# Ring weights and x laid out in DRAM as their on-chip buffers hold them: one load per buffer instead of one per row block

## The chip, the cores and the metric

The kernel runs on the 8 cores of one Trainium2 chip, each with its own copy of the weights. The metric is the device time of the slowest core in microseconds. Cores 0 to 3 hold one latent sequence of 2048 tokens each, cores 4 to 7 eight context sequences of 256 tokens each (2048 tokens too); every core runs the same program, and masks in `mpk` make the difference.

## The reference, cut to what matters

Two trunk layers; `D_MODEL` is 1024, the FFN is 2816 wide. Per layer a modulation vector comes from `silu(c) @ ada_w`, then four mixers on one input projection, merged by gates, an output projection, and a SwiGLU FFN.

```python
mod = silu(c) @ ada_w[l] + ada_b[l]                 # 1024 x 6144
h = rmsnorm(x, norm_mix_g) * (1 + sc_m) + sh_m
z = h @ w_in                                        # 1024 x 6912
y_a = silu(layernorm(conv31(a_val * sigmoid(a_gate)))) @ w_out_a
y_b = hgrn2(q, f_fw, f_bw, i_in, g_out) @ w_out_b   # both directions
y_c = (c_b * conv3(c_c * c_x)) @ w_out_c
y_d = pooled(d_in) @ pool_w * pool_scale
merged = sum(sigmoid(merge)[j] * y[j] for j in abcd)
x = x + g_m * (merged @ w_o)
h = rmsnorm(x, norm_ffn_g) * (1 + sc_f) + sh_f
gate, up = split(h @ ffn_w13)                       # 1024 x 5632
x = x + g_f * ((silu(gate) * up) @ ffn_w2)          # 2816 x 1024
```

After both layers a last RMSNorm gives y; the final scan states are written out as well. All inputs are float32.

## The kernel before, in words

Each core holds x feature-major in SBUF (`K.x`, 128 partitions x 4 groups x 8 blocks of 128 features x 512 tokens, float32), and the normalised `K.h` in bfloat16. Work runs over groups of 512 tokens. TensorE multiplies 128x128 weight blocks with 128x512 of `h`.

**The ring.** Weights come through four buffers `K.wp[0..3]`, 128 partitions x 4096 bfloat16 (1 MB each). `ring_order` (L235) is a list written by hand of 120 loads: which weights, which buffer, and after which event the buffer is free again. `pool_load` (L535) waits on GpSimd for that event of the buffer's last user and issues the load from GpSimd; the transfer turns float32 into bfloat16. `w_pieces` (L504) cuts a load into one to four transfers: a view `(kc p) n -> p kc n` of the weight in DRAM, so that each partition gets 8 (or 2, or 11) rows of 128 to 1024 columns. `mod`, `A`, `CCX`, `WO` are one transfer with 512 columns, `V`, `GD` and `F2` one with 256, `CBD` two with 256, `WAB` two with 1024; `BA` (forget gates, query, output gate of a pair of heads) four, `G` (merge gates of one block of 128 output features) three or four and `F1` (gate and up) two, all with 128 columns. L546 issues them all.

**Order on GpSimd.** `pool_program` (L1924): the constants `cbf`, four `mod` blocks, `BA` 0, `V`, `A`, `BA` 1 (each waits until its buffer is free; `A` waits for the matmuls of the last `mod` block, L750), then the squares of the first norm (L598), the steps of the mixers (`pool_step`, which issues the loads of later blocks), the gates (`pool_gates`, L1660, whose adds are L1679 and whose loads of `G` 2 to 7, `GD` and `WO` stand at fixed places among them), then `F1` and `F2`, each load when a buffer falls free. At the turn to layer 1 it issues `BA` 0, `V`, `BA` 1, `A` after its part of the next norm.

**Order on TensorE.** `pe_program` (L1094): the four `mod` blocks, the sums of the first norm (L616), steps -2 to 17 of the mixers (the first projection is `pe_F`, then `pe_V` with L794; all projections run through `pe_z`, L715), the gates (L981), `pe_wo` (L1045), the FFN (L715 for `F1`, L1087 for `F2`).

**x.** `sp_program` (L1973) loads x on SP's queue as 32 transfers of 128 rows of 512 tokens from `xT` (L1979), and once more during layer 0's gates (L2001), because mixer buffers overwrite x; in layer 1 x is stored to and read back from `xs` (L1984, L2004), a DRAM tensor in the layout of the buffer, with 16 KB a partition.

Of the kernel before, what the change touches and what calls it, by code (L numbers as in the profile page):

```python
# [10 lines left out]
D = 1024  # L11
NT = 2048
KC = 8
NG = 4
GT = 512
L = 2
# [107 lines left out]
def make_mpk(is_sample):  # L124
    p = Pack()
    rep = lambda v: np.broadcast_to(np.asarray(v, np.float32).reshape(1, -1), (128, np.asarray(v).size))
    s = 1.0 if is_sample else 0.0
    p.add("keep", rep([s]))
    p.add("fs", rep([s]))
    p.add("epsD", rep([EPS]))  # L130
    pos = np.arange(256)
    p.add("mCL", rep((pos != 0) * (1.0 - s)))
    p.add("mCR", rep((pos != 255) * (1.0 - s)))
    blk = np.arange(1, 32)
    p.add("FL", rep((blk % 4 != 0) * (1.0 - s)))
    blk0 = np.arange(0, 31)
    p.add("FR", rep((blk0 % 4 != 3) * (1.0 - s)))
    icp = np.zeros((128, 2, 256), np.float32)
    ics = np.zeros((128, 2, 32), np.float32)
    for ch in range(2):  # L140
        for half in range(2):
            w = (2, 4, 8, 16)[2 * ch + half]
            for Lseq, tab in ((256, icp), (32, ics)):
                t = np.arange(Lseq)
                lo = np.clip(t - w // 2, 0, Lseq)
                hi = np.clip(t + w - w // 2, 0, Lseq)
                tab[64 * half:64 * half + 64, ch, :] = (1.0 / (hi - lo).astype(np.float32))[None, :]
    p.add("icp", icp.reshape(128, 512) * (1.0 - s))
    p.add("ics", ics.reshape(128, 64) * s)
    p.add("rmask", rep((np.arange(512) % 32 != 0) * 1.0))  # L150
    sidx = np.arange(128)[:, None]
    tidx = np.arange(128)[None, :]
    same = (sidx // 32) == (tidx // 32)
    p.add("triF", (same & (sidx <= tidx)).astype(np.float32))
    p.add("triB", (same & (sidx >= tidx)).astype(np.float32))
    p.add("zfF", rep((np.arange(8) != 0) * 1.0))
    p.add("zfB", rep((np.arange(8) != 7) * 1.0))
    half = ((np.arange(128)[:, None] // 64) == np.arange(2)[None, :]).astype(np.float32)
    p.add("half", half)
    p.add("halfkeep", half * s)  # L160
    p.add("cmask", ((np.arange(128)[:, None] // 32) == np.arange(4)[None, :]).astype(np.float32))
    return p.build(), p.cols
# [97 lines left out]
    return out  # L260


class Ctx:
    pass

# [21 lines left out]
def write_program(table):  # L287
# [7 lines left out]
    def din(name, shape):  # L295
        return nc.dram_tensor(name, shape, F32, kind="ExternalInput").ap()

    K.xT_d = din("xT", [D, NT])
    K.cpk_d = din("cpk", [128, ncpk])
    K.mpk_d = din("mpk", [128, nmpk])  # L300
    K.cbf_d = din("cbf", [128, 384])
    K.s0_d = din("s0", [L, 2, 2, 128, 64])
    K.ada_w = din("ada_w", [L, D, 6 * D])
    K.w_in = din("w_in", [L, D, N_IN])
    K.w_oa = din("w_out_a", [L, 256, D])
    K.w_ob = din("w_out_b", [L, 256, D])
    K.w_oc = din("w_out_c", [L, 256, D])
    K.pool_w = din("pool_w", [L, 4, 64, 256])
    K.w_o = din("w_o", [L, D, D])
    K.w13 = din("ffn_w13", [L, D, 2 * DFF])  # L310
    K.w2 = din("ffn_w2", [L, DFF, D])
    K.yT_d = nc.dram_tensor("yT", [D, NT], F32, kind="ExternalOutput").ap()
    K.st_d = nc.dram_tensor("st", [8, L, 2, 2, 128, 64], F32, kind="ExternalOutput").ap()
    K.xs_d = nc.dram_tensor("xs", [NG, 128, KC * GT], F32, kind="Internal").ap()
# [182 lines left out]

def w_kc(dram2d, c0, ncols):  # L500
    return dram2d.rearrange("(kc p) n -> p kc n", p=128)[:, :, c0:c0 + ncols]


def w_pieces(K, key):  # L504
    what = key[0]
    if what == "mod":
        return [w_kc(K.ada_w[key[1]], key[2] * 512, 512)], 512
    if what == "BA":
        return [w_kc(K.w_in[key[1]], OFF[n] + key[2] * 128, 128) for n in ("f_fw", "f_bw", "q", "g")], 128
    if what == "V":  # L510
        return [w_kc(K.w_in[key[1]], OFF["i"], 256)], 256
    if what == "A":
        return [w_kc(K.w_in[key[1]], 0, 512)], 512
    if what == "CCX":
        return [w_kc(K.w_in[key[1]], OFF["c_c"], 512)], 512
    if what == "CBD":
        return [w_kc(K.w_in[key[1]], OFF[n], 256) for n in ("c_b", "d")], 256
    if what == "G":
        js = (0, 2, 1) if key[2] < 2 else (0, 2, 1, 3)
        return [w_kc(K.w_in[key[1]], OFF["merge"] + j * 1024 + key[2] * 128, 128) for j in js], 128  # L520
    if what == "GD":
        return [w_kc(K.w_in[key[1]], OFF["merge"] + 3 * 1024, 256)], 256
    if what == "WAB":
        return [w.rearrange("(kc p) n -> p kc n", p=128) for w in (K.w_oa[key[1]], K.w_ob[key[1]])], 1024
    if what == "WO":
        return [w_kc(K.w_o[key[1]], key[2] * 512, 512)], 512
    if what == "F1":
        j = key[2] * 11 + key[3]
        return [w_kc(K.w13[key[1]], j * 128, 128), w_kc(K.w13[key[1]], DFF + j * 128, 128)], 128
    w2 = K.w2  # L530
    return [bass.AP(w2.tensor, w2[key[1], key[2] * 1408:key[2] * 1408 + 1, key[3] * 256:key[3] * 256 + 1].offset,
                    [[D, 128], [128 * D, 11], [1, 256]])], 256


def pool_load(K, key):  # L535
    gp, S = K.gp, K.S
    i = K.turn[key]
    slot = K.order[i][1]
    before = [o for o in K.order[:i] if o[1] == slot]
    if before:  # L540
        gp.wait_ge(S[before[-1][2]], before[-1][3])
    pieces, n = w_pieces(K, key)
    o = 0
    for src in pieces:
        w = int(np.prod(src.shape[1:]))
        gp.e.dma_start(out=K.wp[slot][:, o:o + w].rearrange("p (a b) -> p a b", b=n), in_=src).then_inc(*S[f"w{slot}"].up(key))  # L546
        o += w


def weights(K, key):  # L550
# [1422 lines left out]
def sp_program(K):  # L1973
    sp, S = K.sp, K.S
    sp.e.dma_start(out=K.cpk[:], in_=K.cpk_d).then_inc(*S["cpk"].up(0))
    sp.e.dma_start(out=K.mpk[:], in_=K.mpk_d).then_inc(*S["mpk"].up(0))
    for g in range(NG):
        for kc in range(KC):
            sp.e.dma_start(out=K.x[:, g, kc, :], in_=K.xT_d[kc * 128:(kc + 1) * 128, GS[g]]).then_inc(*S[f"xld{g}"].up(0))  # L1979
    for l in range(L):  # L1980
        if l:
            for g in range(NG):
                sp.wait_ge(S["x_ff"], (l - 1, 1, KC - 1, g))
                sp.e.dma_start(out=K.xs_d[g], in_=K.x[:, g].rearrange("p a b -> p (a b)")).then_inc(*S[f"xst{g}"].up(l))  # L1984
        x_free(K, sp, l, 0)
        for dr in range(2):
            for p in range(2):
                sp.e.dma_start(out=K.s0t[:, dr * 2 + p, :], in_=K.s0_d[l, dr, p]).then_inc(*S["s0"].up(l))
        for U in range(2 * NJ):
            J, u = divmod(U, 2)  # L1990
            p, dr, g = JOBS[J]
            sp.wait_ge(S["stb"], (l, J, u))
            sp.e.dma_start(out=K.st_d[g * 2 + seg_of(J, u), l, dr, p], in_=K.stb[U % 4][:]).then_inc(*S[f"stst{U % 4}"].up((l, U)))
        for g in range(NG):
            if g < 2:
                sp.wait_ge(S["ud"], (l, 1))
            else:
                sp.wait_ge(S["gadd"], (l, KC - 1, 3, 3))
            if l == 0:
                for kc in range(KC):  # L2000
                    sp.e.dma_start(out=K.x[:, g, kc, :], in_=K.xT_d[kc * 128:(kc + 1) * 128, GS[g]]).then_inc(*S[f"xrl{g}"].up(l))  # L2001
            else:
                sp.wait_ge(S[f"xst{g}"], l)
                sp.e.dma_start(out=K.x[:, g].rearrange("p a b -> p (a b)"), in_=K.xs_d[g]).then_inc(*S[f"xrl{g}"].up(l))  # L2004
    for g in range(NG):
        for kc in range(KC):
            i = g * KC + kc
            sp.wait_ge(S["nt"], (("o",), g, kc))
            sp.e.dma_start(out=K.yT_d[kc * 128:(kc + 1) * 128, GS[g]], in_=K.yb[i % NY][:]).then_inc(*S[f"y{i % NY}"].up(i))
    for i in range(NG * KC - NY, NG * KC):  # L2010
        sp.wait_ge(S[f"y{i % NY}"], i)
    for q in range(4):
        sp.wait_ge(S[f"stst{q}"], (L - 1, 28 + q))
# [2 lines left out]
_NC_CACHE = {}  # L2016


def make_in_maps(inp):
    x_prompt = np.asarray(inp["x_prompt"], np.float32)  # L2020
    x_sample = np.asarray(inp["x_sample"], np.float32)
# [3 lines left out]
    cbf = make_cbf()  # L2025
    mpk_s, _ = make_mpk(True)
    mpk_p, _ = make_mpk(False)
    wnames = ["ada_w", "w_in", "w_out_a", "w_out_b", "w_out_c", "pool_w", "w_o", "ffn_w13", "ffn_w2"]
    weights = {n: np.ascontiguousarray(np.asarray(inp[n], np.float32)) for n in wnames}
    in_maps = []  # L2030
    for core in range(8):
        if core < 4:
# [4 lines left out]
        else:  # L2037
# [1 line left out]
            cvec = c_ctx  # L2039
            s0 = np.zeros((L, 2, 2, 128, 64), np.float32)  # L2040
            mpk = mpk_p
        m = {"xT": np.ascontiguousarray(xt.T), "cpk": make_cpk(inp, cvec), "mpk": mpk, "cbf": cbf,
             "s0": np.ascontiguousarray(s0)}
        m.update(weights)
        in_maps.append(m)
# [14 lines left out]
```

## Time and profile before

| What | Value |
|---|---|
| Times of the runs | 3078.28, 2923.88, 3074.99 us (median 3074.99) |
| The profiled execution's own time | 2927.02 us |
| Its span on the slowest core (core 7) | 2925.9 us |
| TensorE matmuls busy | 2387.7 us (82%) |
| VectorE busy | 1436.4 us (49%) |
| GpSimd busy | 1168.7 us (40%) |
| ScalarE busy | 903.1 us (31%) |
| Queue of GpSimd's transfers (q0) | 237296 packets, 95.80 MB written, 27.9% of 16 engines |
| Queue of SP's transfers (q1) | 25632 packets, 45.47 MB, 4.9% |
| HBM read | 218.15 MB |

Busy shares are means over stages with different limits; the chain of work that ended last tells which wait counted where. Bytes of a queue are counted as written, so a load that turns float32 into bfloat16 reads twice its figure. A wait for several things is put down to the one that came last.

### The profile page before, as it was taken

How to read it: one execution, taken by the hardware profiler on the slowest of the kernel's cores; microseconds unless marked ns; L12 is line 12 of the kernel's file. 1: busy time of each engine (PE TensorE's matmuls, PEld its weight loads, DVE VectorE, ACT ScalarE, POOL GpSimd, SP SyncE). 2: the span in 40 equal slices, each digit the busy share in tenths (PEclk: the TensorE clock that was granted, in tenths of full speed). 3: DMA queues.
4: the chain of work that ended last, by engine and by line, in shares of the span. 5: the costliest groups of instructions: out<-in, count | busy, mean ns of one | idle time of the engine just before them, and what ended most of it. 6: DMA issues, size and time to landing. Idle time of an engine off the chain costs nothing.

```text
span 2925.9 us, 36008 instructions; the slowest of 8 cores (2915.1 to 2925.9 us)
## 1 busy us (share of the span) xinstructions
PE 2387.7 (82%) x12024; PEld 1055.8 (36%) x12024; DVE 1436.4 (49%) x1738; ACT 903.1 (31%) x1303; POOL 1168.7 (40%) x1109
## 2 busy tenths in 40 slices
PE   0476776668799999999977766666879999999998
PEld 0132332223344444444434323322334443444443
DVE  0367787656833531221245778756683345122125
ACT  0463555332222231001126445443322224100111
POOL 1574555425854431101147555451585544101111
PEclk9888787789999999999988889777999999999999
DMA  9311122223542345433343111321433233332433
GB/s 199 43 17 17 18 46 32 31 37 32 89 40 31 72 57 67 53 31 37 69 109 39 25 18 19 58 32 22 47 52 64 30 87 30 37 47 30 43 40 115
DMA packets 263108, 143.57 MB, mean 49 GB/s; under 512 B 183696, under 2 KB 247952, under 8 KB 261904
## 3 DMA queue, kind: packets, MB, share of 16 engines
q0 software_dynamic: 237296, 95.80, 27.9%
q1 hardware_dynamic: 25632, 45.47, 4.9%
q8 instruction: 101, 1.65, 0.2%
q14 instruction: 79, 0.65, 0.1%
HBM read 218.15 MB, written 18.87 MB: 81 GB/s over the span
## 4 chain that ended last, share of the span: by engine, by line
PE 59%; DVE 20%; issue 9%; ACT 6%; POOL 2%; DMA 2%; another core or an unknown queue 1%; DVEq 1%; ACTq 0%; POOLq 0%
PE ps L715 38%; PE ps L1087 10%; DVE acc L1427 7%; PE ps L1045 3%; PE ps L1027 2%; DMA wp<-ada_w 1%; DVE sg_t L1530 1%; DVE wk L1611 1%; PE ps L616 1%; DVE ntmp L694 1%; DVE PT L1526 1%; DVE St L1393 1%; DVEq L54 1%; ACT Sbd L1131 1%
## 5 line engine op out<-in xcount | busy, mean ns | idle before, releaser
L715 PE MATMUL ps<-h,wp 128*128 128x512 bf16 x6272 | 1505.8, 396 | 279.3 <-DVE uc_out L1483 46.5
L715 PEld LDWEIGHTS ps<-h,wp 128*128 128x128 bf16 x6272 | 616.0, 101 | 1082.8 <-issue 438.6
L1754 DVE TENSOR_TENSOR act<-ps,sil 128x512 bf16<-128x512 f32 x176 | 121.3, 691 | 484.0 <-PE ps L715 474.8
L546 POOL DMA_DIRECT2D wp<-ffn_w x104 | 94.4, 913 | 629.2 <-PE ps L715 487.3
L1087 PE MATMUL ps<-act,wp 128*128 128x512 bf16 x1408 | 305.5, 379 | 4.1 <-DVE act L1754 4.1
L1350 ACT ACTIVATE sil<-ps 128x512 f32<-128x512 f32 x176 | 104.7, 597 | 644.4 <-PE ps L715 644.4
L1338 ACT ACTIVATE sg<-ps 128x512 f32<-128x512 f32 x256 | 153.0, 598 | 450.1 <-PE ps L715 318.5
L1427 DVE SCALAR_TENSOR_TENSOR acc<-upad,cpk_sb,acc 128x512 f32<-128x512 f32 x240 | 252.2, 1051 | 22.8 <-DVE acc L1427 1.4
L1699 DVE SCALAR_TENSOR_TENSOR x<-ps,mod,x 128x512 f32<-128x512 f32 x192 | 144.1, 750 | 241.9 <-PE ps L1087 194.5
L1131 ACT ACTIVATE Sbd<-St 64x448 bf16<-64x448 f32 x128 | 130.2, 1018 | 335.3 <-DVE St L1393 333.7
L1087 PEld LDWEIGHTS ps<-act,wp 128*128 128x128 bf16 x1408 | 137.5, 98 | 171.1 <-issue 5.9
L1679 POOL TENSOR_TENSOR mt<-mt,pr 128x512 f32<-128x512 f32 x96 | 138.2, 1440 | 145.0 <-DVE pr L1654 144.2
L1654 DVE TENSOR_TENSOR pr<-ps,sg 128x512 f32<-128x512 f32 x128 | 88.2, 689 | 141.3 <-ACT sg L1338 81.7
L1895 POOL TENSOR_TENSOR decx<-e,mpk_sb 128x512 f32<-128x512 f32 x64 | 106.8, 1669 | 109.5 <-DVE St L1393 109.5
L1779 POOL TENSOR_TENSOR vm<-v_tm,mpk_sb 128x512 bf16<-128x512 bf16 x128 | 147.9, 1188 | 0.4
L598 POOL TENSOR_TENSOR sq<-x 128x512 bf16<-128x512 f32 x80 | 91.9, 1168 | 134.7 <-DVE x L1699 84.6
L1793 POOL TENSOR_TENSOR Skb<-St,mpk_sb 128x128 bf16<-128x128 f32 x64 | 56.3, 880 | 194.7 <-DVE St L1393 194.7
L694 DVE TENSOR_TENSOR ntmp<-x,rstd 128x512 f32<-128x512 f32 x128 | 93.2, 763 | 48.9 <-ACT rstd L650 42.1
L1045 PE MATMUL ps<-merged,wp 128*128 128x512 bf16 x512 | 111.8, 379 | 2.9 <-DVE pr L1656 2.9
L546 POOL DMA_DIRECT2D wp<-w_in x88 | 78.2, 907 | 65.3 <-PE ps L750 65.3
L903 PE MATMUL ps<-uhi,dgh 128*128 128x512 bf16 x248 | 102.5, 413 | 0.0
L904 PE MATMUL ps<-ulo,dgh 128*128 128x512 bf16 x248 | 101.6, 410 | 0.0
(169 smaller groups left out, 2600.2 us busy)
## 6 DMA issues: line engine op xcount, KB each, us to landing
wp<-ada_w POOLq DMA_DIRECT2D x24, 1024.0 KB, 8.9
wp<-ffn_w POOLq DMA_DIRECT2D x88, 256.0 KB, 5.1
wp<-w_in POOLq DMA_DIRECT2D x76, 256.0 KB, 6.6
x<-xT SPq DMA_DIRECT2D x64, 256.0 KB, 13.3
wp<-ffn_w POOLq DMA_DIRECT2D x16, 704.0 KB, 7.3
xs<-x SPq DMA_DIRECT2D x4, 2048.0 KB, 6.3
x<-xs SPq DMA_DIRECT2D x4, 2048.0 KB, 12.2
yT<-yb SPq DMA_DIRECT2D x32, 256.0 KB, 2.5
```

What stands on the lines that cost most here:

```text
L546: gp.e.dma_start(out=K.wp[slot][:, o:o + w].rearrange("p (a b) -> p a b", b=n), in_=src).then_inc(*S[f"w{slot}"].up(key))
L694: dve.e.tensor_tensor(out=K.tmp[i % NTMP][:], in0=K.x[:, g, kc, :], in1=K.rstd[g % 2][:], op=ALU.mult).then_inc(*S["nt"].up((tag, g, kc)))
L715: i = K.pe.e.matmul(K.ps[bank][:], lhsT=wt[:, off + kc * step:off + kc * step + 128], rhs=K.h[:, kc, GS[g]], start=(kc == 0), stop=(kc == ...
L1045: i = pe.e.matmul(K.ps[u % 4][:], lhsT=wt[:, o:o + 128], rhs=K.merged[:, m, GS[g]], start=(m == 0), stop=(m == KC - 1))
L1087: i = pe.e.matmul(K.ps[u % 4][:], lhsT=wt[:, o:o + 128], rhs=K.ffa[:, jj, GS[g]], start=(jj == 0), stop=(jj == 10))
L1131: act.e.activation(out=K.Sbd[u][hp, c0:c0 + 7, hp], in_=apx(K.St[u][hp, c0:c0 + 1], [[1, 7], [8, 64]]), func=AF.Copy).then_inc(*S["sbf"].u ...
L1338: act.e.activation(out=K.sg[n % 2][:], in_=K.ps[2 * (n % 3) + 1][:], func=AF.Sigmoid).then_inc(*S["sg"].up((l, m, g, j)))
L1427: dve.e.scalar_tensor_tensor(out=accv, in0=K.upad[:, :, k:k + 64], scalar=cp(K, f"caw{l}", k, 1), in1=accv, op0=ALU.mult, op1=ALU.add).the ...
L1679: gp.e.tensor_tensor(out=acc_out, in0=acc, in1=pr, op=ALU.add).then_inc(*S["gadd"].up((l, m, g, j)))
L1699: dve.e.scalar_tensor_tensor(out=K.x[:, g, n, :], in0=K.ps[u % 4][:], scalar=K.mod[:, l, c0 + n:c0 + n + 1], in1=K.x[:, g, n, :], op0=ALU. ...
L1754: dve.e.tensor_tensor(out=K.ffa[:, jj, GS[g]], in0=K.ps[2 * (u % 2) + 1][:], in1=K.sil[u % 2][:], op=ALU.mult).then_inc(*S["fact"].up((l, ...
L1779: gp.e.tensor_tensor(out=K.vm[J % 2][:, ti].rearrange("p h (v c) -> p (h v) c", c=4), in0=apx(K.v_tm[:, g * 4 + ti, p * 128:p * 128 + 1], ...
```

## The change

The host lays all ring weights into one flat DRAM tensor `wt`: for each load of `ring_order` a block of 128 rows, one for each partition, in the order in which the buffer holds it (`weight_parts`, `weight_places`, `lay_weights`). `pool_load` then issues one transfer for each load, with rows of up to 16 KB of float32 (`V`, `GD` and `F1` have 8 KB, `F2` 11 KB, the three-part `G` 12 KB). x lies in DRAM as `[4, 128, 4096]`, so each group of x is one transfer with rows of 16 KB, at the start and at layer 0's reload. `ring_order`, its buffers and its waits stay as they are, and so do `w_out_c` and `pool_w`. One more column (`ctx`) is put into the pack of masks; nothing in the change reads it.

```diff
+    p.add("ctx", rep([1.0 - s]))
...
+def weight_parts(key):
+
+    what, l = key[0], key[1]
+    if what == "mod":
+        return [("ada_w", l, 0, KC, key[2] * 512, 512)]
+    if what == "BA":
+        return [("w_in", l, 0, KC, OFF[n] + key[2] * 128, 128) for n in ("f_fw", "f_bw", "q", "g")]
+    if what == "V":
+        return [("w_in", l, 0, KC, OFF["i"], 256)]
+    if what == "A":
+        return [("w_in", l, 0, KC, 0, 512)]
+    if what == "CCX":
+        return [("w_in", l, 0, KC, OFF["c_c"], 512)]
+    if what == "CBD":
+        return [("w_in", l, 0, KC, OFF[n], 256) for n in ("c_b", "d")]
+    if what == "G":
+        return [("w_in", l, 0, KC, OFF["merge"] + j * 1024 + key[2] * 128, 128) for j in ((0, 2, 1) if key[2] < 2 else (0, 2, 1, 3))]
+    if what == "GD":
+        return [("w_in", l, 0, KC, OFF["merge"] + 3 * 1024, 256)]
+    if what == "WAB":
+        return [(n, l, 0, 2, 0, 1024) for n in ("w_out_a", "w_out_b")]
+    if what == "WO":
+        return [("w_o", l, 0, KC, key[2] * 512, 512)]
+    if what == "F1":
+        j = key[2] * 11 + key[3]
+        return [("ffn_w13", l, 0, KC, c, 128) for c in (j * 128, DFF + j * 128)]
+    return [("ffn_w2", l, key[2] * 1408, 11, key[3] * 256, 256)]
+
+
+def weight_places():
+
+    at, n = {}, 0
+    for key, _, _, _ in ring_order():
+        w = sum(p[3] * p[5] for p in weight_parts(key))
+        at[key] = (n, w)
+        n += 128 * w
+    return at, n
...
-    K.xT_d = din("xT", [D, NT])
+    K.xT_d = din("xT", [NG, 128, KC * GT])
     K.cpk_d = din("cpk", [128, ncpk])
     K.mpk_d = din("mpk", [128, nmpk])
     K.cbf_d = din("cbf", [128, 384])
     K.s0_d = din("s0", [L, 2, 2, 128, 64])
-    K.ada_w = din("ada_w", [L, D, 6 * D])
-    K.w_in = din("w_in", [L, D, N_IN])
-    K.w_oa = din("w_out_a", [L, 256, D])
-    K.w_ob = din("w_out_b", [L, 256, D])
+    K.wt_at, nwt = weight_places()
+    K.wt_d = din("wt", [nwt])
...
-def w_pieces(K, key):
-    what = key[0]
-    if what == "mod":
-        return [w_kc(K.ada_w[key[1]], key[2] * 512, 512)], 512
...
-    pieces, n = w_pieces(K, key)
-    o = 0
-    for src in pieces:
-        w = int(np.prod(src.shape[1:]))
-        gp.e.dma_start(out=K.wp[slot][:, o:o + w].rearrange("p (a b) -> p a b", b=n), in_=src).then_inc(*S[f"w{slot}"].up(key))
-        o += w
+    o, n = K.wt_at[key]
+    gp.e.dma_start(out=K.wp[slot][:, 0:n], in_=bass.AP(K.wt_d.tensor, o, [[n, 128], [1, n]])).then_inc(*S[f"w{slot}"].up(key))
...
-        for kc in range(KC):
-            sp.e.dma_start(out=K.x[:, g, kc, :], in_=K.xT_d[kc * 128:(kc + 1) * 128, GS[g]]).then_inc(*S[f"xld{g}"].up(0))
+        sp.e.dma_start(out=K.x[:, g].rearrange("p a b -> p (a b)"), in_=K.xT_d[g]).then_inc(*S[f"xld{g}"].up(0))
...
-                for kc in range(KC):
-                    sp.e.dma_start(out=K.x[:, g, kc, :], in_=K.xT_d[kc * 128:(kc + 1) * 128, GS[g]]).then_inc(*S[f"xrl{g}"].up(l))
+                sp.e.dma_start(out=K.x[:, g].rearrange("p a b -> p (a b)"), in_=K.xT_d[g]).then_inc(*S[f"xrl{g}"].up(l))
...
+def lay_weights(inp):
+
+    at, n = weight_places()
+    wt = np.empty(n, np.float32)
+    for key, (o, w) in at.items():
+        blocks = [np.asarray(inp[name], np.float32)[l, r0:r0 + kc * 128, c0:c0 + nc].reshape(kc, 128, nc).transpose(1, 0, 2).reshape(128, kc * nc)
+                  for name, l, r0, kc, c0, nc in weight_parts(key)]
+        wt[o:o + 128 * w] = np.concatenate(blocks, axis=1).reshape(-1)
+    return wt
...
+        xq = xt.T.reshape(KC, 128, NG, GT).transpose(2, 1, 0, 3).reshape(NG, 128, KC * GT)
+        m = {"xT": np.ascontiguousarray(xq), "cpk": make_cpk(inp, cvec), "mpk": mpk, "cbf": cbf,
```

## Rows read from the trace of the kernel before

**Rows 1.** The page: the chain that ended last, its share by engine.
```profile
PE 59%; DVE 20%; issue 9%; ACT 6%; POOL 2%; DMA 2%; another core or an unknown queue 1%; DVEq 1%; ACTq 0%; POOLq 0%
```

**Rows 2.** Waits: engine, line, waited for; us in total, times, longest.
```profile
POOL wp L546 <- PE ps L715: 553.1, 46, 14.9
...
PE ps L750 <- DMA wp<-ada_w: 71.0, 4, 29.2
...
PE ps L715 <- DMA wp<-w_in: 21.6, 1, 21.6
```

**Rows 3.** The chain in order of time: start us, us, engine, line.
```profile
3.19 41.12 DMA wp<-ada_w
...
77.21 2.64 POOL wp L546 x3
...
734.89 3.04 POOL wp L546 x4
...
1277.36 152.12 PE ps L715 x704
...
1523.74 15.09 DMA wp<-w_in
```

**Rows 4.** Timeline of the start: start us, us, engine, line, operation, [idle before, releaser].
```profile
1.96 53.72 SPq L1979 DMA_DIRECT2D x<-xT  x32
...
73.95 0.99 PE L750 MATMUL ps<-cs_bf,wp 128*128 128x1 bf16 x32 [15.53 <-DMA wp<-ada_w]
...
75.48 4.37 POOL L546 DMA_DIRECT2D wp<-w_in  x5 [28.61 <-PE ps L750]
79.83 4.06 POOL L598 TENSOR_TENSOR sq<-x 128x512 bf16<-128x512 f32 x4
...
94.94 3.20 PE L715 MATMUL ps<-h,wp 128*128 128x512 bf16 x8 [10.03 <-POOL h L639]
```

**Rows 5.** DMA queues from 2 to 74 us: packets, MB written, share.
```profile
q0 software_dynamic: 7360, 5.14, 54.1%
q1 hardware_dynamic: 4863, 9.49, 52.8%
```

**Rows 6.** Stretches: from:to, us, busy by engine, then granted clock, DMA share, GB/s written.
```profile
207.50:208.00 0.50, 0.50 (x9) 0.30 (x9) 0.40 (x2) 0.50 (x3) 0.50 (x2) 1.00 1.25 209
...
796.00:798.00 2.00, 2.00 (x10) 0.69 (x8) 0.69 (x1) 0.44 (x2) 1.05 (x2) 1.00 1.04 397
...
974.00:998.00 24.00, 24.00 (x113) 10.88 (x112) 10.35 (x15) 5.27 (x8) 9.69 (x11) 1.00 1.09 216
...
1522.00:1524.00 2.00, 0.00 (x0) 0.00 (x0) 0.00 (x0) 0.00 (x0) 2.00 (x4) 0.50 0.53 46
...
1524.00:1534.00 10.00, 0.58 (x2) 0.29 (x3) 0.00 (x0) 0.00 (x0) 5.03 (x6) 0.50 1.35 124
...
2193.00:2195.00 2.00, 2.00 (x11) 0.94 (x10) 0.60 (x2) 0.60 (x1) 1.27 (x1) 1.00 1.03 442
...
2376.00:2396.50 20.50, 20.50 (x97) 9.27 (x95) 9.70 (x13) 1.89 (x3) 7.33 (x8) 1.00 1.08 257
2392.00:2394.00 2.00, 2.00 (x11) 0.90 (x10) 1.02 (x2) 0.00 (x0) 0.00 (x0) 1.00 1.82 181
```

**Rows 7.** Two lines of GpSimd's issues: ns min/median/max, first and last start.
```profile
L546 POOL DMA_DIRECT2D wp<-w_in x88: 873/903/961, 30.8 to 2274.7; - x88
...
L1926 POOL DMA_DIRECT2D cbf_sb<-cbf x1: 741/741/741, 1.6 to 1.6; - x1
```

**Rows 8.** Timeline of VectorE in the gates of layer 0.
```profile
741.97 0.75 DVE L1656 SCALAR_TENSOR_TENSOR pr<-ps,cpk_sb,sg 128x512 f32<-128x512 f32 x1 [1.36 <-POOL merged L1679]
```

**Rows 9.** Timeline at the turn from layer 0 to layer 1.
```profile
1520.20 8.83 POOL L546 DMA_DIRECT2D wp<-w_in  x10
1533.42 3.57 PE L715 MATMUL ps<-h,wp 128*128 128x512 bf16 x8 [21.63 <-DMA wp<-w_in]
...
1538.96 6.53 PE L794 MATMUL ps<-wp,h 128*128 128x256 bf16 x32 [1.97 <-DMA wp<-w_in]
...
1550.97 1.58 POOL L639 TENSOR_SCALAR h<-ntmp,am,mod 128x512 bf16<-128x512 f32 x1 [21.94 <-DVE ntmp L694]
```

More of the change, by code:

```diff
@@ L302, in write_program @@
     K.s0_d = din("s0", [L, 2, 2, 128, 64])
-    K.ada_w = din("ada_w", [L, D, 6 * D])
-    K.w_in = din("w_in", [L, D, N_IN])
-    K.w_oa = din("w_out_a", [L, 256, D])
-    K.w_ob = din("w_out_b", [L, 256, D])
+    K.wt_at, nwt = weight_places()
+    K.wt_d = din("wt", [nwt])
     K.w_oc = din("w_out_c", [L, 256, D])
     K.pool_w = din("pool_w", [L, 4, 64, 256])
-    K.w_o = din("w_o", [L, D, D])
-    K.w13 = din("ffn_w13", [L, D, 2 * DFF])
-    K.w2 = din("ffn_w2", [L, DFF, D])
     K.yT_d = nc.dram_tensor("yT", [D, NT], F32, kind="ExternalOutput").ap()
@@ L494, in by_dir @@
     return a if dr == 0 else backward(a)
-def w_kc(dram2d, c0, ncols):
-    return dram2d.rearrange("(kc p) n -> p kc n", p=128)[:, :, c0:c0 + ncols]
-def w_pieces(K, key):
-    what = key[0]
-    if what == "mod":
-        return [w_kc(K.ada_w[key[1]], key[2] * 512, 512)], 512
[L508 to L532, printed above, removed]
 def pool_load(K, key):
@@ L2027, in make_in_maps @@
     mpk_p, _ = make_mpk(False)
-    wnames = ["ada_w", "w_in", "w_out_a", "w_out_b", "w_out_c", "pool_w", "w_o", "ffn_w13", "ffn_w2"]
-    weights = {n: np.ascontiguousarray(np.asarray(inp[n], np.float32)) for n in wnames}
+    weights = {n: np.ascontiguousarray(np.asarray(inp[n], np.float32)) for n in ("w_out_c", "pool_w")}
+    weights["wt"] = lay_weights(inp)
     in_maps = []
@@ L2041, in make_in_maps @@
             mpk = mpk_p
-        m = {"xT": np.ascontiguousarray(xt.T), "cpk": make_cpk(inp, cvec), "mpk": mpk, "cbf": cbf,
+        xq = xt.T.reshape(KC, 128, NG, GT).transpose(2, 1, 0, 3).reshape(NG, 128, KC * GT)
+        m = {"xT": np.ascontiguousarray(xq), "cpk": make_cpk(inp, cvec), "mpk": mpk, "cbf": cbf,
              "s0": np.ascontiguousarray(s0)}
```

## The prediction, with its working

> **What bounds the kernel now.** I read the shares of the chain first [rows 1]: 59% of the span is TensorE's, 20% VectorE's, and DMA has 2%. A change that touches only transfers can win little beyond that 2% and the issue time that GpSimd spends on transfers. The waits then say where TensorE waited for a load [rows 2]: 71.0 us in four waits on `wp<-ada_w`, 21.6 us in one wait on `wp<-w_in`. A further wait for a load of 1.97 us follows that one [rows 9], and that is all; every other load of the ring arrives before it is wanted. The chain in order of time [rows 3] puts the first sum at the very start, the second at the turn from layer 0 to layer 1 (1523.74 us), and shows one more thing, four load issues of GpSimd on the chain at 734.89 us (the same piece stands again at 2137.40 us, in layer 1). Inside the FFN the chain is one unbroken piece of 704 matmuls, 152.12 us, and GpSimd waits for TensorE to free a buffer there (553.1 us over 46 waits [rows 2]), so the loads of `F1` and `F2` lie wholly under matmuls.
>
> The start in detail [rows 4]: SP issues the 32 transfers of x from 1.96 us on and takes 53.72 us for it; TensorE gets the last of the four `mod` blocks at 73.95 us; GpSimd, which had to wait for that block's matmuls, issues five loads for 4.37 us, then squares x for 4.06 us, and the first projection (`pe_F`) starts at 94.94 us. From 2 to 74 us the queues moved 9.49 MB of x and constants (q1) and 5.14 MB into the ring (q0), counted as written; the ring's loads turn f32 into bf16, so they read twice that. Read were 9.49 + 2 x 5.14 = 19.8 MB in 72 us, or 275 GB/s [rows 5].
>
> **What a wider row is worth.** The code gives the rows: `mod`, `A`, `WO` and x are read in rows of 2 KB, `BA`, `G`, `F1` in rows of 512 B, and x's second copy `xs` in rows of 16 KB. The stretches [rows 6], in bytes read: a lone `mod` block 2 x 209 = 418 GB/s, x from `xT` 397, x from `xs` 442, four `F1` loads (512 B rows, the only kind in flight) 2 x 181 = 362. With several streams in flight it is less: `BA`, `V`, `A` of layer 1 together ran at 2 x 124 = 248. One pair compares row sizes in the same place: the second half of x beside four `F1` loads (4.2 + 2 x 1.05 = 6.3 MB read) took 24 us in layer 0, with 2 KB rows, and 20.5 us in layer 1, with 16 KB rows: 262 against 307 GB/s, a factor of 1.17, although only x's rows differed. So rows matter in company, and hardly when a load is alone.
>
> **The change, part by part.**
>
> *Start.* Before the last `mod` block is whole, x (8.39 MB), four `mod` blocks (8.39), and the constants (1.36) have to be read: 18.1 MB. Both queues keep their share, since rows stay equal on both (2 KB each before, 16 KB each after); and as all of it must come anyway, another share would not move the end. At 275 x 1.17 = 322 GB/s that takes 56 us; at 430, between the lone 418 and 442, 42 us. I take 350, nearer the first, as here both streams get wide rows and not one alone: 52 us, plus 2 us to the first packet, plus 3 us for stragglers (19.8 - 18.1 = 1.7 MB of later loads had already passed the last `mod` block, 6 us at 275; I halve it). The block lands at 57 instead of 73.9: **17 us**. Bounds: 0 (the rate stays) and 73.9 - 44 = 30.
> The Trainium skill, DMA: Bandwidth & Descriptors, table Specifications, asks for only 512 B a transfer for line rate, and every row before the change has that; by this rule the sum of the start is only what follows under issues. The stretch with 512 B rows at 362 agrees, the one at 248 does not. The Trainium skill gives in that same table 358 GB/s as a core's share of HBM; by that the 18.1 MB are an estimate of 51 us, near my 52.
>
> *Issues on GpSimd.* One load issue is 903 ns in the median, and one with 128 rows 741 [rows 7]. Of the ring's 224 issues 120 remain (the loads in `ring_order`). Only those on the chain count. At the start five become two: 4.37 - 2 x 0.88 = **2.6 us**. In the gates (L1666) four become one at 734.89 and at 2137.40, 2.7 us less on GpSimd each time; VectorE had waited 1.36 us for GpSimd's next sum [rows 8] and is itself busy between, so **1.4 us twice**, 2.7 twice at most, 0 at least. Elsewhere the saving is hidden: in the FFN by GpSimd's wait for a buffer, at the turn by 21.94 us in which GpSimd then waits for VectorE [rows 9]. The changed instruction itself could cost 0.74 to 0.94; with one in place of two to four it makes no loss.
>
> *Turn of the layers.* GpSimd issues ten loads from 1520.20 on; TensorE has the first (`BA`, four pieces, 2.1 MB read) at 1533.42 after 21.63 us of waiting, and waits 1.97 us again for `V` [rows 9]. The first packets come near 1523 (stretch 1522 to 1524, half busy [rows 6]). After: one issue, first packets again near 1523, 2.1 MB at 350 = 6 us, so 1529; `V` follows 3 us later, before TensorE's 3.57 us with `BA` are over, so the second wait goes too. 4.4 + 2.0 would be 6.4; I take **5** for stragglers as above. Bounds: at 248 GB/s 1531.5, so 2; at 430, 7.5. The granted clock stood at 0.50 there, the lower of TensorE's two levels (1.2 GHz), while TensorE had nothing to do; it is idle for some 16 us still, so I count no gain from the clock.
>
> *No cost:* SP's x reloads (L2001) hide behind the gates (no wait on them appears); SP's 32 issues become four, and behind them in SP's order stands only the load of `s0t`, which waits for the first norm (`x_free`) anyway. `pool_wc` is not touched. The new column of `mpk` adds 512 B. Nothing gains a wait: each load keeps its buffer's wait.
>
> Sum: 17 + 2.6 + 5 + 2 x 1.4 = 27.4 us. The profiled execution took 2927.0 (span 2925.9 and 1.1 around it): 2927.0 - 27.4 = 2899.6, so **2900**. The three runs shown go from 2923.88 to 3078.28 with a median of 3074.99; the profiled one lies with the lowest, and my time is for an execution like it.
>
> **The rivals.**
> 1. *Forecast*: wide rows lift the rate in company. Chance 0.58, 2890 to 2912.
> 2. *Rows were wide enough* (the rate at the start is set by the bytes that all cores ask for at once): only issues are saved, 2.6 + 2.8, and about 2 at the turn. 2927 - 7 = 2920. For it: 397 with 2 KB rows against 442 with 16 KB when x is alone. Against: the factor 1.17. Chance 0.20. The rule of the Trainium skill (DMA: Bandwidth & Descriptors, Specifications, 512 B) would lead here.
> 3. *Lone rate everywhere*: 30 + 2.6 + 7.5 + 5.4 = 45, 2882. For it: a `mod` block alone has 418 even with 2 KB rows. Against: at the start two queues share, all cores start at once, and 307 was the most that a mixed stretch showed. Chance 0.10.
> 4. *Slower*: a 16 KB row that is converted on the way flows worse than small ones. An engine then has 8 rows of a load instead of 64 to overlap; no converted row above 2 KB is in this trace. Place: the start. At 200 GB/s the 18.1 MB take 91 us, the block lands 22 us late, and with the issues saved (5.4) and nothing gained at the turn it is 2927 + 22 - 5 = 2944. It decides below 18.1 / (73.9 + 5.4 - 5) = 244 GB/s, and it costs 2% (59 us) only below about 137. Against: `xs`, 16 KB rows without conversion, is the fastest stretch of all. The FFN would stay hidden: an `F1` block of 1 MB has 64 of the 704 matmuls before it, 152.12 x 64 / 704 = 13.8 us, which 76 GB/s would meet. Chance 0.12.
>
> **How the numbers follow.** Rival 1 fills 2890 to 2912; the range reaches to 2882 for rival 3 and to 2924 for rival 2 with the 3 us between the profiled run and the lowest. That leaves out rival 4 and half of 3, with tails of 1 and 2, some 2 in 10. A measurement of this kernel tells about 2% (59 us) from no change. More than that can come only in rival 3 with a gain I did not see (0.05); slower by it only in rival 4 at a very low rate (0.03); within it 0.92.
>
> **What would show it.** In the changed profile: q0 and q1 of the first 55 us at some 350 GB/s read (rival 2: 275, rival 4: under 244); the last L750 wait over at about 57 us and the first L715 at 75; two issues, not five, ahead of the squares; the wait before L715 at the turn near 17 us instead of 21.63 and none before the L794 behind it; one issue at the gates of m = 3 and VectorE's wait of 1.36 us gone; the 152 us FFN piece unchanged. The forecast is wrong if the last `mod` block lands after 67 us or before 48, or if the FFN piece gets a gap.

## The result, and the profile after

The changed kernel takes 0.9893 of the time before, with a 95% interval of 0.9862 to 0.9923; its runs have a median of 2899.87 us, and the profiled execution took 2897.43 us (2927.02 before), with a span of 2896.3 us on its slowest core, core 2. Some executions of either kernel are 1 to 11% longer on some of their cores, so stages are taken from undisturbed executions and cores (for `again` below, whose execution took 2926.71 us, from cores 0 to 3). The shortest executions of the two kernels, 2921.51 and 2897.43 us, are 24.1 us apart, a ratio of 0.9918. The profiled execution of the kernel before, from which the prediction subtracts and from which the stages come, took 5.5 us more than its shortest.

Where the time went is best seen by stages. I took for each core the first start of the lines that begin a stage (last `mod` block, first projection, first gate, first `pe_wo`, first `F2`, and so on in layer 1) from the view of one line's instructions, and the median over the cores; the medians of differences don't add up exactly, and there is one profiled execution of each kernel. The stages won add up to 28.8 us, more than the 24.1 between the shortest executions; which stage holds the difference is not known.

| Stage, us | before | after | won |
|---|---|---|---|
| start, to the matmuls of the last `mod` block | 71.00 | 61.45 | 9.6 |
| from there to the first projection | 20.10 | 16.80 | 3.3 |
| mixers, layer 0 | 573.05 | 570.15 | 2.9 |
| gates, layer 0 | 304.10 | 302.90 | 1.2 |
| first `pe_wo` to first `F2`, layer 0 | 228.30 | 227.30 | 1.0 |
| `F2` of one half to the end of the FFN, layer 0 | 311.25 | 311.30 | 0 |
| turn: FFN's last matmul to the next projection | 21.20 | 18.60 | 2.6 |
| from there to `V` (L794) | 4.90 | 3.30 | 1.6 |
| mixers, layer 1 | 529.10 | 524.95 | 4.2 |
| gates, layer 1 | 304.10 | 302.85 | 1.3 |
| first `pe_wo` to first `F2`, layer 1 | 225.30 | 224.20 | 1.1 |
| to the last matmul of the FFN, layer 1 | 311.30 | 311.30 | 0 |

The chain of the changed kernel, as [rows 1]:

```profile
PE 58%; DVE 21%; issue 10%; ACT 6%; POOL 2%; DMA 2%; DVEq 1%; another core or an unknown queue 1%; ACTq 0%; POOLq 0%
```

Its waits, as [rows 2] (engine, line, waited for; us in total, times, longest): the start's wait for loads fell from 71.0 to 57.9, the turn's from 21.6 to 18.5, and the second wait at the turn is gone.

```profile
POOL wp L543 <- PE ps L711: 597.3, 46, 14.8
...
PE ps L746 <- DMA wp<-wt: 57.9, 4, 28.6
...
PE ps L711 <- DMA wp<-wt: 18.5, 1, 18.5
```

The timeline of the start and of the turn, as [rows 4] and [rows 9]. SP has issued x within 3.13 us; the last `mod` block is there at 60.88 instead of 73.95 (slowest cores), two issues stand ahead of the squares, and the first projection starts at 78.56 instead of 94.94. At the turn TensorE has `BA` 10.04 us after GpSimd's first issue instead of 13.22, and `V` follows without a wait.

```profile
1.96 3.13 SPq L1974 DMA_DIRECT2D x<-xT  x4
...
60.88 0.99 PE L746 MATMUL ps<-cs_bf,wp 128*128 128x1 bf16 x32 [6.26 <-DMA wp<-wt]
...
62.42 1.05 POOL L543 DMA_DIRECT2D wp<-wt  x2 [19.19 <-PE ps L746]
63.48 4.03 POOL L594 TENSOR_TENSOR sq<-x 128x512 bf16<-128x512 f32 x4
...
78.56 3.57 PE L711 MATMUL ps<-h,wp 128*128 128x512 bf16 x8 [10.03 <-POOL h L635]
...
1503.33 2.19 POOL L543 DMA_DIRECT2D wp<-wt  x4
1513.37 3.52 PE L711 MATMUL ps<-h,wp 128*128 128x512 bf16 x8 [18.45 <-DMA wp<-wt]
1516.72 1.91 PE L790 MATMUL ps<-wp,h 128*128 128x256 bf16 x16
```

The queues of the changed kernel from 2 to 60.9 us (packets, MB written, share), as [rows 5]:

```profile
q1 hardware_dynamic: 864, 9.55, 53.2%
q0 software_dynamic: 777, 4.76, 47.3%
```

Read were 9.55 + 2 x 4.76 = 19.1 MB in 58.9 us, 324 GB/s, where the kernel before had 275. GpSimd's issues (page: busy us, mean ns), as [rows 7], and VectorE in the gates, as [rows 8]: an issue takes 553 ns, and the wait of 1.36 us for GpSimd is gone from VectorE's line.

```profile
L543 POOL DMA_DIRECT2D wp<-wt x120 | 66.2, 553 | 805.2 <-PE ps L711 597.3
```

```profile
722.52 0.74 DVE L1652 SCALAR_TENSOR_TENSOR pr<-ps,cpk_sb,sg 128x512 f32<-128x512 f32 x1
```

### The profile page after: what moved, and what is told of

Read it like the earlier page. It is cut to its first block, busy times and chain, and to the rows that moved or that the text cites. A ratio compares the mean times of both kernels' runs of the same rounds, so it can differ in the third digit from the quotient of the medians.

```text
span 2896.3 us, 35631 instructions; the slowest of 8 cores (2890.9 to 2896.3 us)
## 1 busy us (share of the span) xinstructions
PE 2368.0 (82%) x11807; PEld 1054.8 (36%) x12024; DVE 1428.3 (49%) x1738; ACT 902.7 (31%) x1303; POOL 1040.7 (36%) x1005
## 4 chain that ended last, share of the span: by engine, by line
PE 58%; DVE 21%; issue 10%; ACT 6%; POOL 2%; DMA 2%; DVEq 1%; another core or an unknown queue 1%; ACTq 0%; POOLq 0%
PE ps L711 38%; PE ps L1083 10%; DVE acc L1423 7%; PE ps L1041 3%; PE ps L1023 2%; DMA wp<-wt 2%; DVE sg_t L1526 2%; DVE wk L1607 1%; PE ps L612 1%; DVE ntmp L690 1%; DVE St L1389 1%; DVE PT L1522 1%; DVEq L54 1%; DVE em_t L1538 1%
## 5 line engine op out<-in xcount | busy, mean ns | idle before, releaser
L543 POOL DMA_DIRECT2D wp<-wt x120 | 66.2, 553 | 805.2 <-PE ps L711 597.3
L901 PE MATMUL ps<-uhi,dgl 128*128 128x512 bf16 x248 | 101.2, 408 | 0.0
## 6 DMA issues: line engine op xcount, KB each, us to landing
x<-xT SPq DMA_DIRECT2D x8, 2048.0 KB, 19.1
x<-xs SPq DMA_DIRECT2D x4, 2048.0 KB, 13.1
```

## The experiments

The theory to begin with was that of the prediction: in the start many streams flow at once, and wider rows let more through; the rest is GpSimd's issue time. Rivals were that rows had been wide enough and something else of the new layout counts, and that the mixers, which had won 2.9 and 4.2 us that nobody had counted on, gained from less traffic. All stage times of the experiments stand here, as in the table above; "to proj." is from the last `mod` block to the first projection, "head" the stretch from `pe_wo` to `F2` in layer 0, "turn" goes to the next projection and "V" from there to L794 in layer 1.

```
               start  to proj.  mixers 0  gates 0   head    turn     V    mixers 1
before         71.00    20.10    573.05    304.10  228.30   21.20   4.90   529.10
after          61.45    16.80    570.15    302.90  227.30   18.60   3.30   524.95
x_only         62.60    20.10    572.95    304.10  228.30   22.10   3.80   528.60
w_only         41.75    38.70    571.00    302.85  227.30   18.75   3.35   525.25
pieces         61.15    18.90    572.70    302.90  227.20   19.25   4.35   528.40
narrow         63.60    18.40    573.95    302.90  227.25   22.80   3.35   527.55
dense_narrow   63.70    18.35    573.60    302.80  227.30   23.20   3.40   527.10
x_pad          62.05    20.20    574.05    304.10  228.30   21.65   4.40   528.95
x_late         42.95    16.80    572.10    302.80  227.30   18.65   3.35   524.90
late_early     43.85    16.80    571.95    302.85  227.30   10.85   7.25   525.80
issue_pad      61.40    20.85    566.75    303.70  228.60   18.80   3.35   519.95
pad_multi      61.40    20.50    573.75    303.60  228.50   19.30   3.30   526.35
pad_single     61.10    17.60    565.45    302.90  227.25   19.05   3.35   519.20
again          61.95    16.80    573.10    302.80  227.30   18.55   3.35   524.05
```

**x alone (x_only).** The kernel before with

```diff
-        for kc in range(KC):
-            sp.e.dma_start(out=K.x[:, g, kc, :], in_=K.xT_d[kc * 128:(kc + 1) * 128, GS[g]]).then_inc(*S[f"xld{g}"].up(0))
+        sp.e.dma_start(out=K.x[:, g].rearrange("p a b -> p (a b)"), in_=K.xT_d[g]).then_inc(*S[f"xld{g}"].up(0))
```

(x is declared, laid out and loaded again later as in the change.)

> The kernel before with x alone laid out in rows of 16 KB; the weights and their issues stay as they were. Theory 1 (the start is set by the rate at which 18.1 MB flow, and each stream's row width counts): the last mod block lands at about 66 us (median over cores; 71.0 before, 61.5 with both), GpSimd still issues five loads there, the mixers and gates keep their old times; about 2921 us against 2927. Theory 2 (only issues count, rows are wide enough): 71 us and 2927. Theory 3 (the narrower stream loses its turns to the wider one, since the engines alternate between the queues packet by packet): x lands early, the mod blocks late, the last of them still at 66 to 71.

0.9978 (0.9967 to 0.9989), 2916.47 us. The queues from 15 to 25 us:

```profile
q1 hardware_dynamic: 212, 2.98, 86.5%
q0 software_dynamic: 212, 0.21, 14.1%
```

Both queues got the same number of packets, 212 each, and a packet is a row: so x (16 KB) took 2.98 MB, the `mod` blocks (2 KB read) 0.42. After x was through, the ring's loads ran alone, still in rows of 2 KB, at 336 GB/s read (from 45 to 55 us):

```profile
q0 software_dynamic: 1669, 1.68, 116.0%
```

The block landed at 62.6, nearly as early as with both parts. So x's layout alone gives almost the whole gain of the start to the last block, 8.4 of 9.6 us.

**Weights alone (w_only).** The changed kernel with x as before (the same lines back).

> The changed kernel with x in rows of 2 KB again, 32 transfers. Theory 1: the last mod block at about 66 us, all that GpSimd's issues gave stays: about 2904. Theory 2: as the changed kernel, 2898. Theory 3 (turns by packet): the mod blocks with 16 KB rows take most of the bandwidth beside x's 2 KB rows, so the last of them lands far earlier, about 35 to 45 us, x later, and the kernel is faster than the changed one, about 2880 unless x's first group or the later groups are then late.

0.9931 (0.9911 to 0.9950), 2902.43 us. Here the ring has the wide rows and x starves; the timeline shows the last block at 41.94 on the slowest core, and the squares waiting for x until 66:

```profile
41.94 0.99 PE L746 MATMUL ps<-cs_bf,wp 128*128 128x1 bf16 x32 [6.66 <-DMA wp<-wt]
...
65.97 1.67 ACT L592 ACTIVATE sq<-x 128x512 bf16<-128x512 f32 x3 [51.51 <-DMA x<-xT]
```

The third theory's turns by packet are what happened; its early time did not come, as x's first group was late. And when x was alone in its old layout, from 75 to 85 us, it ran at only 267 GB/s, although the ring's rows of the same 2 KB had run alone at 336:

```profile
q1 hardware_dynamic: 1468, 2.67, 97.5%
```

That made the step between rows a suspect, rather than their width.

**Only the step between x's rows (x_pad).** The kernel before with

```diff
-    K.xT_d = din("xT", [D, NT])
+    K.xT_d = din("xT", [D, NT + 512])
```

and a host that pads each row with zeros, so that the step between rows is 10 KB and not 8 KB.

> The kernel before with x's rows in DRAM 10 KB apart instead of 8 KB; rows are still 2 KB wide, transfers and issues unchanged. In w_only x alone, in 2 KB rows 8 KB apart, ran at only 267 GB/s at the end of the start, while mod rows of 2 KB, 24 KB apart, ran alone at 336 in x_only. If the step of 8 KB, a power of two, is what slows x, the last mod block lands at about 63 us instead of 71 and the time is about 2918; if the width does, 71 us and 2923.

**Narrow rows out of one stretch (narrow, dense_narrow).** `narrow`: one transfer for each load, blocks stored as (block, partition, column); `dense_narrow`: the same, and x as (group, block, partition, column) in 32 transfers.

```diff
-    gp.e.dma_start(out=K.wp[slot][:, 0:n], in_=bass.AP(K.wt_d.tensor, o, [[n, 128], [1, n]])).then_inc(*S[f"w{slot}"].up(key))
+    b = weight_parts(key)[0][5]
+    gp.e.dma_start(out=K.wp[slot][:, 0:n].rearrange("p (a b) -> p a b", b=b),
+                   in_=bass.AP(K.wt_d.tensor, o, [[b, 128], [128 * b, n // b], [1, b]])).then_inc(*S[f"w{slot}"].up(key))
...
```

> One transfer for each load, but the blocks in DRAM in the order block, partition, column, so the rows are as narrow as before (512 B to 4 KB) though all of a load lies in one stretch of memory; x keeps its 16 KB rows. Theory 1 (row width is what counts in the start, and an issue with more rows costs GpSimd more): the last mod block at about 66 us as in x_only, an issue at about 0.9 us, two of them ahead of the squares: about 2913. Rival (it is the one stretch of memory, or the number of transfers, not the row): 61 us and 2898 as the changed kernel.

> Both streams in narrow rows (x and mod blocks 2 KB, the rest 512 B up), but every transfer out of one dense stretch of memory; x in 32 transfers as before, the ring with one transfer for each load. If the row's width set the slow start of the kernel before, the last mod block is at about 71 us again. If it was the spread of the rows over memory (steps of 8 KB in x, 24 and 27 KB in the weights), it stays at 62 to 64 as in narrow. The ring's issues cost as in narrow either way; about 2921 or 2912.

`narrow`: 0.9964 (0.9950 to 0.9978), 2912.79 us. The profiled executions of `x_pad` and `dense_narrow` took 2916.31 and 2913.63 us, with 2921.17 to 2923.21 for the kernel before beside them. Their queues from 15 to 55 us, first the kernel before, then `x_pad`, `dense_narrow` and the changed kernel:

```profile
q1 hardware_dynamic: 3037, 5.53, 53.5%
q0 software_dynamic: 3042, 3.07, 53.2%
```

```profile
q0 software_dynamic: 3317, 3.35, 57.8%
q1 hardware_dynamic: 3317, 6.04, 51.2%
```

```profile
q0 software_dynamic: 3265, 3.29, 58.7%
q1 hardware_dynamic: 3267, 5.95, 49.6%
```

```profile
q0 software_dynamic: 494, 3.60, 52.3%
q1 hardware_dynamic: 451, 6.39, 49.5%
```

Read in those 40 us (q1 + 2 x q0): 292, 319, 313 and 340 GB/s on these slowest cores, and 296, 319, 318 and 340 in the median over the cores. Rows of 2 KB in both streams, with nothing changed but 8 KB to 10 KB between x's rows, bring the block to 62.05 (61.1 to 63.4 on the eight cores, 68.8 to 74.8 before); 16 KB rows bring it to 61.45, dense rows of 2 KB to 63.70. So of the 9.6 us of the start 9.0 are the step of x's rows, and width gives 0.6 to 2.3. In the rate, width has about half of the gain (319 to 340, after 296 to 319 for the step); that half goes to x, whose last group lands at 57.0 us (median over the cores) in the changed kernel and at 64.0 in `x_pad`, and hardly to the block. The run times say less than the stage: `x_pad` lies 5 to 7 us under the kernel before, not 9.

At the turn `narrow` and `dense_narrow` say the opposite: with rows of 512 B the projection comes 22.80 and 23.20 us after the FFN, though each load is one transfer out of one stretch, against 18.60 with 16 KB. About 1 us of this is the issue: the one transfer of `BA` with its 4096 rows takes GpSimd 1.75 us, and its first packet starts 2.7 us after the issue begins (1.8 in the changed kernel, medians over the cores). From that packet to the projection it is 10.8 us in `narrow`, 10.7 in the kernel before and 8.0 in the changed one.

**Wide rows, as many transfers as before (pieces).**

```diff
+    k = max(2, len(weight_parts(key)))
+    w = n // k
+    for i in range(k):
+        gp.e.dma_start(out=K.wp[slot][:, i * w:(i + 1) * w], in_=bass.AP(K.wt_d.tensor, o + i * w, [[n, 128], [1, w]])).then_inc(*S[f"w{slot}"].up(key))
...
```

> The changed layout, but each load cut into as many transfers as before, and at least two (rows of 2 to 8 KB out of one block), so GpSimd's issue time is about that of before while rows stay wide. Theory 1: the last mod block at 61 to 63 us as in the changed kernel, but six issues instead of two ahead of the squares (2 us lost), the 7 us won in the two mixer stages and the 2.4 us in the gates gone: about 2910. Rival (the mixers gained because there is less DMA traffic, not because of issues): mixers keep their gain, about 2903.

0.9948 (0.9924 to 0.9971), 2907.42 us. The turn has 19.25 us with pieces of 4 KB rows: there it is mainly the row of 512 B that costs, and the count of transfers little. The mixers lost what they had won (572.70, 528.40). The gates kept theirs, which I had not expected; the lines of GpSimd's issues in `pieces` and `narrow` (count, busy us, mean ns) show why:

```profile
L546 POOL DMA_DIRECT2D wp<-wt x276 | 149.1, 552 | 771.8 <-PE ps L714 570.4 <-PE ps L1086 145.8 <-PE ps L749 52.6
```

```profile
L544 POOL DMA_DIRECT2D wp<-wt x120 | 137.8, 1150 | 773.4 <-PE ps L713 570.5 <-PE ps L1085 145.2 <-PE ps L748 57.3
```

Four issues of 552 ns are 2.2 us, not the 3.55 of before, and one with narrow rows has a mean of 1150: what an issue costs goes with the rows that it describes, and in both runs the gates take 302.90 us as in the changed kernel.

**GpSimd's issue time without the transfers (issue_pad, pad_multi, pad_single).** Behind each load GpSimd fills a tile of 128x32 several times, each waiting for the last.

```diff
+    for j in range((2, 6, 10, 14)[len(weight_parts(key)) - 1]):
+        if K.idles:
+            gp.wait_ge(S["idle"], K.idles)
+        K.idles += 1
+        gp.e.memset(K.idle[:], 0.0).then_inc(*S["idle"].up(K.idles))
...
```

`pad_multi` has (0, 6, 10, 14), `pad_single` (2, 0, 0, 0).

> The changed kernel, where GpSimd fills a small idle tile behind each load, so often that a load takes about the GpSimd time that its one to four issues took before; no transfer is added. If the 3.8 and 3.3 us that the mixers won (first projection to first gate, layer 0 and 1), and the 3.3 us between the last mod block and the first projection, are GpSimd's issue time, they go, while the last mod block stays at 61.5 us and the turn at 18 to 19 us: about 2909. If it was the traffic (fewer transfers and packets), the mixers keep their gain: about 2902.

> As issue_pad, but GpSimd's idle work stands only behind loads that were two to four transfers before (BA, CBD, G, WAB, F1), not behind mod, V, A, WO, F2. issue_pad lost the start's share of the issues (first projection at 82.2 us against 78.3) and the head of the FFN (1.3 us), but its mixers took 567 and 523 us (layer 0 and 1; 574 and 533 before, 570 and 528 in the changed kernel) instead of losing their gain. If the mixers' gain comes from the multiple issues there (CBD, G), they go back to 573 and 531 here. If GpSimd's time does not set the mixers' time, they stay at 570 and 528.

> As issue_pad, but the idle work (0.4 us) only behind loads that were one transfer before (mod, V, A, CCX, GD, WO, F2). If a later GpSimd behind each mod load is what makes the mixers faster than in the changed kernel, they take about 565 and 521 us here, and the start is as in the changed kernel, with 0.4 us more: about 2887. If not, 570 and 528, and 2898.

`issue_pad`: 0.9910 (0.9892 to 0.9927), 2896.07 us; `pad_multi` 2909.97 and `pad_single` 2887.48, one profiled execution each, beside 2922.54. The pauses as the timeline has them, behind `A` and behind `BA` ahead of the squares:

```profile
64.38 0.39 POOL L551 MEMSET idle<- 128x32 f32 x2
...
65.61 3.30 POOL L551 MEMSET idle<- 128x32 f32 x14
```

In `issue_pad` they take back what had been put down to issues: 16.80 to 20.85 us ahead of the first projection (20.10 before the change), 302.90 to 303.70 in the gates (two thirds of their gain), 227.30 to 228.60 in the head. That part is shown. In the mixers they do not: `issue_pad` makes them faster, 566.75 and 519.95, so that neither of its two expected times came. `pad_multi` takes them to 573.75 and 526.35, which decides for neither of its expectations; `pad_single` to 565.45 and 519.20, as expected. A pause of 0.39 us of GpSimd behind each load that had been one transfer (in the mixers eight `mod` blocks and `CCX`) goes with mixers that are some 5 us faster in each layer. So the mixers' time does not go with the sum of GpSimd's work. That it goes with when this work comes beside other engines' is a guess: no run here tells which instruction meets which.

**The changed kernel again (again).** The same program.

> The changed kernel once more, as a control on how far the stage times of one profile repeat: mixers 570 and 528 us within 1 us, last mod block at 61 to 62, turn 18 to 19, if they are the kernel's; differences of 2 us and more would mean that the stage differences between the kernels are no more than such scatter.

Its stages are those of cores 0 to 3. All stages repeat within 0.9 us but one: the mixers of layer 0 have 573.10, as before the change (571.05 on the same four cores in the first profile). So their 2.9 us are within what one profile scatters; the 4.2 us of layer 1 came again (524.05).

**Later groups of x after the third block (x_late).** The changed kernel with

```diff
+        if g == 1:
+            sp.wait_ge(S["modmm"], (0, 2))
         sp.e.dma_start(out=K.x[:, g].rearrange("p a b -> p (a b)"), in_=K.xT_d[g]).then_inc(*S[f"xld{g}"].up(0))
```

> The changed kernel with one wait more: SP issues groups 1 to 3 of x only after the matmuls of the third mod block. If the start is limited by the bytes read until the last mod block is whole, at the 335 GB/s that the changed kernel and its parts showed, then 11.9 MB instead of 18.1 MB are needed: the last mod block at about 41 us instead of 61, the first projection at about 59 instead of 78, and the later groups of x still arrive in time: about 2879 against 2898. If the ring's own queue sets the pace, the block stays at about 61 and the time at 2898.

0.9858 (0.9829 to 0.9887), 2880.92 us. The slowest core's last block:

```profile
43.40 0.99 PE L746 MATMUL ps<-cs_bf,wp 128*128 128x1 bf16 x32 [6.55 <-DMA wp<-wt]
```

11.9 MB at 335 had said 41; 42.95 came, and the 18.5 us reached the first projection whole. So the start is limited by the bytes that have to come first, and a new order of them was worth 18.5 us to the last block, where the new layout was worth 9.6.

**BA and V earlier at the turn (late_early).** `x_late` and, in `pool_quarters`,

```diff
+        if g == NG - 1 and tag[-1] == "m":
+            for key in (("BA", tag[0], 0), ("V", tag[0])):
+                pool_load(K, key)
         pool_squares(K, tag, g)
...
```

The same two loads are taken out behind `pool_quarters`.

> x_late, and GpSimd issues layer 1's first BA and V loads ahead of its last squares of the norm between the layers instead of after them. TensorE's wait at the turn, 18.5 us in the changed kernel, was for the BA load, issued 8 us after the FFN's last matmul; its buffer falls free about 15 us before that matmul. If the wait is only the late issue, it falls to under 3 us and the time is about 15 us below x_late's, 2864; if the first projection then waits for something else of the norm (its group 3, the gates' signals), about 5 us are won, 2874.

0.9852 (0.9830 to 0.9874), 2880.48 us: hardly faster than `x_late`, a miss. The issue came only 1.7 us ahead of the start of the FFN's last matmul (8.8 us behind it in `x_late`, on every core), since GpSimd first has an affine that waits for VectorE, and TensorE had the load 12.65 us after the issue began:

```profile
1472.94 1.07 POOL L635 TENSOR_SCALAR h<-ntmp,am,mod 128x512 bf16<-128x512 f32 x1 [5.35 <-DVE ntmp L690]
1473.96 1.13 POOL L543 DMA_DIRECT2D wp<-wt  x2
...
1486.61 3.57 PE L711 MATMUL ps<-h,wp 128*128 128x512 bf16 x8 [10.55 <-DMA wp<-wt]
...
1494.46 5.29 PE L790 MATMUL ps<-wp,h 128*128 128x256 bf16 x32 [4.28 <-DMA wp<-wt]
```

The turn fell from 18.65 to 10.85; half of these 7.8 us went to a new wait for `V`. TensorE is then 3.9 us earlier at `V`, the last quarter of the norm behind it some 2.4 us, and the profiled execution ends 2.0 us earlier (2878.80 against 2880.84); the medians of the runs are 0.4 apart. While the loads ran, SP stored the last group of x. The store took 14 to 17 us from issue to landing on the eight cores, and 7 in `x_late`, where the loads came behind it; the `BA` load took 10.6 to 15.4 us against 8.4 to 10.7. So store and load took longer when they ran at once; a run with the store moved away was not made.

## Why the prediction was right or wrong

The time was right: 2900 forecast, 2899.87 the median and 2897.43 the profiled run, inside 2882 to 2924 and within 2% as given 0.92. That it came so near is luck. Of the sum of 27.4 us the start was 7.4 us too large, and the two heads and the mixers, which the sum put at nothing, gave 2.1 and 7.1 in the stages (2.9 of the 7.1 did not repeat). And the sum was taken from an execution of 2927.02 us, while the shortest one took 2921.51: between the shortest executions 24.1 us were won.

- *Start, 17 us: wrong in its mechanism, too large in size.* The block was forecast for 57 and came at 60.88 on the slowest core, 61.45 in the median: 13.1 us won from slowest to slowest, 9.6 in the median. The rate was 324 GB/s. That is near the 322 that the factor 1.17 gives, and not the 350 that was taken because both streams get wide rows: at 324 the 18.1 MB and the same 5 us make 60.9. The step that failed is the reading of the factor 1.17 as the worth of a row's width. In that pair of stretches [rows 6] x changed from `xT` to `xs`, and with it not only the row's width but the step between rows, from 8 KB to none. `x_pad` changed the step alone and had 9.0 of the 9.6 us. In the gates of layer 0, where the pair was read, the step explains less. From SP's first issue of the second half of x to the last landing of it and of the `F1` loads beside it, the medians over the cores are 237 GB/s read in the kernel before, 254 in `x_pad`, 246 in `dense_narrow`, and 276 in `x_only` and 274 in `narrow`, both with 16 KB rows of x and 2 transfers instead of 16. So there more than half of the gain is the width of the rows or the number of transfers; no run separates these two. The Trainium skill, DMA: Bandwidth & Descriptors, section Latency and other measured facts, tells of copies between HBM tensors whose row pitch is a large power of two: at 2 MiB and more they slow down, and a few KiB of padding bring the rate back. The runs here show something like it at 8 KB with 2 KB rows: 292 GB/s, and 319 with 2 KB of padding. That the cause is one and the same is not shown.
- *Rival 2, rows were wide enough.* The Trainium skill's 512 B for line rate (DMA: Bandwidth & Descriptors, Specifications) would lead there. For the landing of the last block its premise was nearly right: rows of 2 KB had all but 0.6 to 2.3 us. Its conclusion was not, as the step could still be mended. For the turn the premise was wrong, and the 512 B did not hold: rows of 512 B took 22.80 us, 4 KB 19.25.
- *Shares of the queues.* That both keep their share because rows stay equal was right (494 and 451 packets in 40 us), and `x_only` and `w_only` show what happens otherwise. That another share would not move the end was wrong for the last block: `w_only` had it at 41.75, 20 us earlier than the changed kernel. Nor did it help: the first projection, which needs x as well, came at 80.6 against 78.25.
- *Issues ahead of the squares, 2.6 us: 3.3.* An issue of 128 rows takes 553 ns, not 0.88 us.
- *Gates, 1.4 us twice: 1.2 and 1.3.* The wait of VectorE went, as said, and `issue_pad` takes 0.8 us back.
- *Turn, 5 us: 4.2* (2.6 and 1.6). The wait fell to 18.45, not to 17; the second went. It was mostly the wide row here, as forecast: `pieces`, with as many transfers as before in rows of 4 KB, has 19.25.
- *"Elsewhere the saving is hidden": wrong.* The two `F1` loads that GpSimd issues ahead of the FFN's squares were 3.54 us and are 1.09; that won 1.0 and 1.1 us, and the pauses took it back. The mixers' 4.2 us in layer 1 were not foreseen either, and their cause stays open; the 2.9 in layer 0 did not repeat.
- *FFN unchanged: right,* 311.25 and 311.30.
- *Rivals 3 and 4:* the lone rate did not come (324 to 340 against 430), and 16 KB rows that are converted flow no worse than 2 KB rows (340 GB/s read alone in `x_late` from 25 to 35 us, 336 in `x_only`).

## What to carry to other kernels

Before a transfer is made wider, change one thing at a time: here the step between rows in DRAM, the row's width, the number of issues and the order of transfers each have a price of their own, and a stretch that compares two layouts mixes them. Where everything waits for the first megabytes, ask first which of them are needed first: one wait on SP's queue was worth 19 us more (2899.87 to 2880.92), the whole new layout 24 between the shortest executions.

## What the runs showed of the hardware that was not expected

Two queues with work send one row each in turn, whatever its size: with 16 KB rows against 2 KB (1 KB as written) a stream had 2.98 MB in 212 packets while the other had 0.21 in 212. Even the constants suffered: `cbf`, with rows of 1.5 KB, landed 9.7 us after its issue before the change and 14.2 after it, beside x's 16 KB rows. And an issue of the ring on GpSimd costs by its rows: 553 ns with 128 rows, 903 in the median before with 1024, 1745 with 4096 in `narrow`. (The one issue of `cbf`, 128 rows at the very start, takes 715 to 741 ns.)

When all cores load at once, none of the layouts of these experiments read more than 343 GB/s a core in any 40 us, while a lone block of 2 KB rows had 418 [rows 6].

With a pause of 0.39 us on GpSimd behind each load that had been one transfer, the mixers are some 5 us faster in each layer (`pad_single`, 2887.48 us); why is open.
